# Hybrid encoder layer: the last attention steps, the joint softmax and the first units of the output projection in another order

**Trace summary.** How to read it: one execution, slowest core, us unless ns; L and a number is a source line. 1 busy time by engine, 2 the same in 40 slices (tenths; PEclk the granted TensorE clock), 3 DMA queues, 4 the chain that set the end, 5 groups by cost and what they waited for, 6 DMA issues and landing times. The chain is left out here.

```text
span 1734.6 us, 21678 instructions
## 1 busy us (share of the span) xinstructions
PE 1695.2 (98%) x7949; PEld 1403.1 (81%) x7949; DVE 1121.5 (65%) x1409; ACT 712.0 (41%) x1256; POOL 624.8 (36%) x488
## 2 busy tenths in 40 slices
PE   7999999999999999999999899999999999999997
PEld 6888888888888888887888687788888888888886
DVE  7866665655568784425556767877656566647877
ACT  6433233332444553424434456633333333344453
POOL 3365554543352111118010301446545444345112
PEclk9999999999999999999999899999999999999999
DMA  6232233233853455332110165322343233484362
GB/s 215 68 112 92 92 127 122 91 112 114 309 174 103 150 148 163 118 99 74 50 60 13 57 208 184 108 88 92 98 136 107 91 116 107 148 291 146 98 231 91
DMA packets 160985, 216.98 MB, mean 125 GB/s; under 512 B 12848, under 2 KB 99056, under 8 KB 160880
## 3 DMA queue, kind: packets, MB, share of 16 engines
q1 hardware_dynamic: 153136, 188.73, 34.2%
q10 hardware_dynamic: 6896, 24.19, 4.0%
q0 software_dynamic: 848, 2.69, 0.5%
HBM read 162.09 MB, written 52.95 MB: 124 GB/s over the span
## 5 line engine op out<-in xcount | busy, mean ns | idle before, releaser
L1998 PE MATMUL ps<-xg,ring 128*128 128x512 f32 x1120 | 436.3, 390 | 0.4 <-DVE uu L1258 0.4
L2000 PE MATMUL ps<-xg,ring 128*128 128x512 f32 x1120 | 435.8, 389 | 0.0
L1999 PE MATMUL ps<-xg,ring 128*128 128x512 f32 x1120 | 435.7, 389 | 0.0
L1998 PEld LDWEIGHTS ps<-xg,ring 128*128 128x128 f32 x1120 | 210.2, 188 | 44.6 <-issue 1.5
L1999 PEld LDWEIGHTS ps<-xg,ring 128*128 128x128 f32 x1120 | 210.2, 188 | 43.8
L2000 PEld LDWEIGHTS ps<-xg,ring 128*128 128x128 f32 x1120 | 210.2, 188 | 43.7
L2061 PE MATMUL ps<-ring 128*128 128x512 f32 x616 | 240.3, 390 | 0.8 <-DVE ring L1167 0.8
L2063 PE MATMUL ps<-ring 128*128 128x512 f32 x616 | 239.7, 389 | 0.0
L2062 PE MATMUL ps<-ring 128*128 128x512 f32 x616 | 239.7, 389 | 0.0
L685 ACT ACTIVATE ring<-t_sum 128x512 fp32r<-128x512 f32 x160 | 100.3, 630 | 276.8 <-PE ps L2000 168.4
L1174 DVE TENSOR_TENSOR ring<-raw,ring 128x1024 fp32r<-128x1024 f32 x64 | 82.2, 1284 | 142.5 <-ACT ring L714 128.5
(11 more groups left out here) (218 smaller groups left out, 2787.3 us busy)
## 6 DMA issues: line engine op xcount, KB each, us to landing
st_op<-hd_dram SPq DMA_DIRECT2D x154, 256.0 KB, 2.7
raw<-in_w_gate_dram SPq DMA_DIRECT2D x20, 1024.0 KB, 6.4
raw<-in_w_up_dram SPq DMA_DIRECT2D x20, 1024.0 KB, 5.4
raw<-in_w_in_dram SPq DMA_DIRECT2D x40, 512.0 KB, 3.9
hd_dram<-u_b SPq DMA_DIRECT2D x64, 256.0 KB, 6.3
wd<-in_w_down_dram SPq DMA_DIRECT2D x18, 768.0 KB, 7.2
hd_dram<-hst SPq DMA_DIRECT2D x48, 256.0 KB, 6.3
raw<-in_w_out_dram SPq DMA_DIRECT2D x24, 512.0 KB, 3.6
```

The costliest lines, as they stand in the source:

```text
L1998: pe.matmul(acc, hi[:, a, :], x_hi, start=(a == 0 and not more), stop=False, skip_group_check=more)
L1999: pe.matmul(acc, hi[:, a, :], x_lo, start=False, stop=False, skip_group_check=more)
L2000: mm = pe.matmul(acc, lo[:, a, :], x_hi, start=False, stop=(a == HALF_D - 1), skip_group_check=more)
```

**Old kernel.**

| what | value |
|---|---|
| time, median of 3 runs | 1736.49 us (1735.12 to 1736.8) |
| profiled execution: its time / its span | 1736.42 us / 1734.6 us |
| TensorE (PE) busy | 1695.2 us, 98% of the span |
| VectorE (DVE) busy | 1121.5 us, 65% |
| ScalarE (ACT) busy | 712.0 us, 41% |
| GpSimd (POOL) busy | 624.8 us, 36% |
| mean granted TensorE clock | 0.994 |
| VectorE 128x1024 subtraction (L1174), x64 | mean 1284 ns |

**Reference program.**

```python
x = x + 0.5 * rmsnorm(swiglu(rmsnorm(x, g_ffn1_pre), ...), g_ffn1_post)
h = rmsnorm(x, g_mix_pre)                       # x: 1024 tokens x 1024, f32
z = h @ w_in                                    # -> u (256) | q | k | v (12 heads x 64)
a_pool = pool_mixer(z[..., :256], w_pool_lin, pool_scale)
# three groups of four heads, dilated windows (128,1), (512,4), (2048,16), ALiBi
outs[g], lses[g] = dilated_window_attention(q[g], k[g], v[g], window, dilation, slopes[g])
alpha = softmax(stack(lses), axis=0)            # the joint softmax over the three groups
a_attn = concat(outs[g] * alpha[g])
x = x + rmsnorm(concat(a_pool, a_attn) @ w_out, g_mix_post)
x = x + 0.5 * rmsnorm(swiglu(rmsnorm(x, g_ffn2_pre), ...), g_ffn2_post)
```

**Change tried.**

- The row copies of the statistics of group 1 move forward, into units 18 and 19 of the input projection; the statistics of group 2 are turned in halves, the maxima as soon as they exist. Each group has its own buffer of rows and is turned back in its own step.
- In steps from 19 on, scores come ahead of the values on TensorE, and the maxima ahead of the copy of the values on VectorE.
- Unit 0 of the output projection belongs to the list behind the input projection; the coefficients are turned after it, with the outputs of block 2 between the two turns. The turned blocks use four banks of PSUM (4 to 7) in place of two.
- The outputs are multiplied on VectorE in six pieces of 128x1024 elements, between its other work, and no longer on GpSimd. The high and low parts of the weights have a semaphore of their own.
- `OUT_TURN` puts two of the four transposes of normalized tiles one unit later, and their copies on ScalarE ahead of the next unit's high part.
- The store and the sum of squares of the last token tile come behind the first SiLU of the second feed-forward part on ScalarE.

The diff, cut to its core:

```diff
-STAT_EXP = 6
+STAT_EXP = 7
...
-OUT_NORM, OUT_TURN = (10, 12, 19, 20, 22), (12, 14, 20, 22)
+OUT_NORM, OUT_TURN = (10, 12, 19, 20, 22), (12, 15, 21, 22)
...
-    (18, "mid"): [("step", 15)], (18, "end"): [("step", 16)],
-    (19, "mid"): [("step", 17)], (19, "end"): [("step", 18)],
+    (18, "mid"): [("step", 15)], (18, "end"): [("stat", 12), ("step", 16)],
+    (19, "mid"): [("outw", 0), ("stat", 13), ("step", 17)], (19, "end"): [("stat", 14), ("step", 18)],
...
-AFTER_IN = [("v", 12), ("v", 13), ("step", 19), ("v", 14), ("step", 20), ("v", 15), ("stat", 16), ("step", 21),
-            ("stat", 17), ("stat", 18), ("step", 22), ("stat", 19), ("pool", 20), ("pool", 21),
-            ("step", 23), ("pool", 22), ("pool", 23), ("step", 24), ("stat", 24), ("stat", 25), ("stat", 26), ("stat", 27),
-            ("step", 25), ("nat", 28), ("out", 0), ("step", 26)]
-
-
+AFTER_IN = [("stat", 15), ("v", 12), ("step", 19), ("v", 13), ("pool", 0), ("step", 20), ("v", 14), ("pool", 1),
+            ("step", 21), ("v", 15), ("pool", 2), ("pool", 3), ("step", 22), ("stat", 24), ("stat", 25), ("step", 23),
+            ("nat", 0), ("step", 24), ("stat", 27), ("stat", 28), ("step", 25), ("outx", 0), ("nat", 1), ("step", 26),
+            ("unit", 0)]
+
+SCORES_FIRST = 19
...
+V_NO, POOL_NO = (*range(12), 16, 17, 19, 21), (18, 20, 22, 23)
+STAT_NO = {12: (1, 0, 0), 13: (1, 0, 1), 14: (1, 1, 0), 15: (1, 1, 1), 24: (2, 0, 0), 25: (2, 1, 0), 27: (2, 0, 1), 28: (2, 1, 1)}
+TR_NAT, TR_ROWS, TR_COEF, TR_END = (26, 29), 30, 36, 47
+TURNED_IN = {2: (34, 35), 3: (37, 38), 4: (39, 40), 5: (41, 42), 6: (43, 44), 7: (45, 46)}
+TR_BANK = [4 + b % 4 for b in range(8)] + [7] * 9 + [5, 7, 5, 7, 5, 7, 5, 7, 5, 7, 5, 7, 5] + [6, 7, 4, 5] + [6, 7, 4]\
+    + [5, 6, 7, 4, 5, 6, 7, 4, 5, 6]
+TR_ON_DVE = (1, 3, 5, 7, 9, 11, 16, 21, 26, 28, 29, 35, 36, 38, 42, 46)
+TR_ON_ACT = [b not in TR_ON_DVE for b in range(TR_END)]
...
-        rows_ = over(96, "rows", [HPG, 2, 2, SEQ])
+        rows_ = [over(96, "rows1", [HPG, 2, SEQ]), over(0, "rows2", [HPG, 2, SEQ])]
...
             def first_steps(p):
                 silu_tail(p, X_T, 0)
+                if p:
+
+                    x_store(R_MIX + NT - 1)
+                    sq2(Q_FFN[1] + NT - 1, junk_f[:, :])
...
             def joint_softmax():
                 out_hi(1)
                 act.wait_ge(stat_step, STAT_EXP)
                 e = nat[:, 0, :, :].rearrange("p g n -> p (g n)")
                 act.activation(e, e, ACT.Exp).then_inc(stat_exp, 1)
-                for b in range(TR_ROWS, TR_COEF):
-                    if TR_ON_ACT[b]:
-                        copy_coef_rows(tr_copy, b)
+                hi_proj(OUT_U0 + 2)
+                for b in range(TR_ROWS, TR_ROWS + 4):
+                    copy_coef_rows(tr_copy, b)
                 copy_turned(2)
-                for l in range(3, OUT_UNITS):
+                out_x_hi(2)
+                copy_turned(3)
+                for l in range(4, OUT_UNITS):
+                    out_hi(l - 1)
                     copy_turned(l)
-                    out_hi(l - 1)
-
-            def out_hi(n):
+
+            def out_x_hi(n):
                 tiles = OUT_TILES[n // OUT_UNITS]
                 if n < OUT_UNITS:
-                    for b in (TR_POOL + 2 * n, TR_POOL + 2 * n + 1) if n < 2 else turned_in(n):
+                    for b in POOL_NO[2 * n:2 * n + 2] if n < 2 else TURNED_IN[n]:
                         tr_copied(act, b)
-                hi_proj(OUT_U0 + n, mixT[:, n % OUT_UNITS, tiles[0] * P:(tiles[-1] + 1) * P])
+                act.wait_ge(used, OUT_U0 + n - 2)
+                x = mixT[:, n % OUT_UNITS, tiles[0] * P:(tiles[-1] + 1) * P]
+                act.activation(hs_out[0][:, n % 3, 0:x.shape[-1]], x, ACT.Copy).then_inc(hi_done, 1)
+
+            def out_hi(n):
+                hi_proj(OUT_U0 + n)
+                out_x_hi(n)
...
@@ -1073,12 +1093,12 @@
                 for n in range(3 * OUT_UNITS - 1):
                     if n % OUT_UNITS == OUT_UNITS - 1:
                         evac_mix(n // OUT_UNITS)
-                    if OUT_EARLY <= n + 2 < 3 * OUT_UNITS:
-                        out_hi(n + 2)
                     for i in range(HT):
                         if n == OUT_TURN[i]:
                             x_hi(Q_FFN[1] + i, 6)
                             x_copy(Q_FFN[1] + i, 6)
+                    if OUT_EARLY <= n + 2 < 3 * OUT_UNITS:
+                        out_hi(n + 2)
...
-                for i in range(EARLY, NT):
+                for i in range(EARLY, NT - 1):
...
             def items(todo):
                 for what, n in todo:
                     if what == "step":
@@ -1494,53 +1517,68 @@
                             dve.wait_ge(pT_done, n - 1)
                             c = 1 if n - 2 < 2 * NT else 0
                             dve.tensor_copy(probsT[:, n % 2, c, :], ps[:, 4 + c, :]).then_inc(pT_dve, 1)
+                        if SCORES_FIRST <= n < NTILES:
+                            maxima(n)
                         if 0 <= n - 3 < NTILES:
-                            dve.wait_ge(pv_done, n - 2)
-                            dve.tensor_copy(o_all[:, n - 3, :], ps[:, 6, 0:HPG * HEAD]).then_inc(o_done, 1)
-                        if n < NTILES:
+                            copy_values(n - 3)
+                        if n < SCORES_FIRST:
                             maxima(n)
-                    elif what == "out":
-                        out_lo(n)
-                    elif what != "nat" and not TR_ON_ACT[n]:
-                        (copy_v if what == "v" else copy_stat)(tr_copy, n)
+                    elif what == "outw":
+                        out_w_lo(n)
+                    elif what == "outx":
...
+            def stats_back(k):
+
+                b = TR_NAT[k]
+                dve.wait_ge(tr_done, b + 1)
+                back = ps[:, TR_BANK[b], 0:2 * NT * HPG].rearrange("p (s n) -> p s n", s=2)
+                step(dve.tensor_copy(nat[:, 0, k + 1, :], back[:, 0, :]))
+                dve.tensor_copy(nat[:, 1, k + 1, :], back[:, 1, :]).then_inc(tr_dve, 1)
+
+            def first_stats():
+                dve.wait_ge(smax_done, NT)
                 step(dve.tensor_copy(nat[:, 0, 0, :], m_neg[:, 0:NT * HPG]))
                 dve.wait_ge(exp_done, NT)
                 step(dve.tensor_copy(nat[:, 1, 0, :], den[:, 0:NT * HPG]))
-                dve.wait_ge(tr_done, TR_NAT + 1)
-                back = ps[:, TR_BANK[TR_NAT], 0:4 * NT * HPG].rearrange("p (g s n) -> p g s n", g=2, s=2)
-                for t in (0, 1):
-                    a = dve.tensor_copy(nat[:, t, 1:3, :], back[:, :, t, :])
-                    step(a) if t == 0 else a.then_inc(tr_dve, 1)
-                tr_copied(dve, TR_NAT)
+                stats_back(0)
                 all_steps()
                 step(dve.tensor_tensor(m_all[:, :], nat[:, 0, 0, :], nat[:, 0, 1, :], ALU.min))
+
+            def last_stats():
+                stats_back(1)
                 all_steps()
                 step(dve.tensor_tensor(m_all[:, :], m_all[:, :], nat[:, 0, 2, :], ALU.min))
                 all_steps()
-
-                def each(ap):
-                    return ap.rearrange("p (o n) -> p o n", o=1).to_broadcast([P, NGROUP, NT * HPG])
-
                 step(dve.tensor_tensor(nat[:, 0, :, :], each(m_all[:, :]), nat[:, 0, :, :], ALU.subtract))
                 assert steps[0] == STAT_EXP
-                out_lo(1)
+
+            def joint_softmax():
...
                 dve.tensor_tensor(nat[:, 0, :, :], nat[:, 0, :, :], each(m_all[:, :]), ALU.mult).then_inc(coef_done, 1)
                 dve.wait_ge(coef_done, 1)
                 dve.tensor_copy(coef[:, 0:NT * HPG], nat[:, 0, 0, :]).then_inc(coef_done, 1)
-                for b in range(TR_ROWS, TR_COEF):
-                    if not TR_ON_ACT[b]:
-                        copy_coef_rows(tr_copy, b)
+                dve.wait_ge(coef_done, 2)
+                scale_out(dve, 0, 0).then_inc(scaled, 1)
+                scale_out(dve, 0, 1).then_inc(scaled, 1)
+                out_lo(1)
+                out_w_lo(2)
+                copy_turned(2)
                 tr_copy(TR_COEF, coef[:, NT * HPG:], ps[:, TR_BANK[TR_COEF], 0:2 * NT * HPG])
-                copy_turned(2)
-                for l in range(3, OUT_UNITS):
-                    copy_turned(l)
-                    out_lo(l - 1)
+                tr_copied(dve, TR_COEF)
+                scale_out(dve, 1, 0).then_inc(scaled, 1)
+                out_x_lo(2)
+                copy_turned(3)
+                scale_out(dve, 1, 1).then_inc(scaled, 1)
+                out_lo(3)
+                copy_turned(4)
+                scale_out(dve, 2, 0).then_inc(scaled, 1)
+                out_lo(4)
+                copy_turned(5)
+                scale_out(dve, 2, 1).then_inc(scaled, 1)
+                out_lo(5)
+                copy_turned(6)
+                out_lo(6)
+                copy_turned(7)
+
...
 
-        def scale_out(eng, g):
```

(172 more changed lines are left out.)

76 lines of the change are left out of this document (39 added, 37 removed).

**After the run.** Run time stayed within half a per cent, down by 0.24%.

| | before | changed |
|---|---|---|
| time, median of 9 runs | 1736.49 us (1734.11 to 1736.8) | 1732.14 us (1728.57 to 1733.38) |
| ratio to before, 95% interval | | 0.9976 [0.9967, 0.9985] |
| profiled execution: time / span | 1736.42 / 1734.6 us | 1733.21 / 1731.4 us |

The kernel became faster by 0.24%, 4.35 us by the medians, where 12 us were forecast (1724.5, with a range of 1719 to 1732).

What follows compares the result with a forecast made beforehand. TensorE, busy for 98% of the span, was taken as the bound, through its waits and lower clock. The gains 3 + 1 + 2.5 + 2.5 + 3 = 12 us took 1736.5 to 1724.5 us, between 1719 and 1732.

Steps and rivals of the forecast that it cites:

- TensorE is what counts, by where it waits and by its clock: Whole kernel: TensorE is busy for 98% of the span, so its waits and stretches below full clock decide the time.
- First place: Joint softmax and early output-projection units: 3 us of unit 2's wait, 1 of idle time and 2.5 of clock come back.
- a denser order should return about 1 us of the idle time: 960 to 1000 us: of TensorE's 6.2 us idle, 3.4 outside the longest wait, about 1 us comes back.
- The term for the clock: 960 to 1000 us: the granted clock of 0.87 and 0.88 costs 5.0 us; half, 2.5 us, comes back.
- Its mechanism, GpSimd's products holding up VectorE: Joint softmax: GpSimd's output products and VectorE's subtraction, 3.84 us for 128x256, seemed to have held each other up.
- VectorE has room for most of 7.7 us of products: Six 128x1024 products cost VectorE 7.7 us; its idle 6.2 and 8.6 us in two stretches take most of it.
- Second place: Transposes of normalized tiles: two turns a unit later return 2.5 us of the two waits for y, 3.3 us.
- Third place: Second feed-forward part: the first SiLU ahead of the last sum of squares returns about 3 of 3.7 us of wait.
- a part would return as a later wait: Second feed-forward part: what the SiLU swap does not return of 3.7 us may reappear as a wait for the last tile.
- the way to a slower kernel that was named: Products exposed ahead of the low parts, nothing else back there, SiLU and turns only shift waits: about 1740.6 us; slower: 0.05.

**Why the change brought 4 us and not 12.**

The time fell from 1736.49 to 1732.14 us. The main cause of so small a gain is that the new order made two waits of TensorE for PSUM banks, 3.97 and 3.60 us long and each with a lower clock behind it, which took back most of what it won: with the transposes of one value block written to the other of two PSUM banks (and the blocks behind it, which alternate, the other way round), and the transposes of normalized tiles and their copies at their old places, everything else as changed, the kernel took 1722.49 us, 0.9929 of before [0.9916, 0.9941]. That is 9.65 us less by the medians, or 8.2 us by the ratios (0.9976 less 0.9929, of 1736 us).

**"TensorE is what counts, by where it waits and by its clock": right.** The number of its products is the same in both kernels, and the gains and losses that the traces show are idle stretches and stretches at the lower clock. Its busy time, in which the lower clock is contained, is 1695.2 us in both, so the 3.2 us between the two profiled spans are idle time.

**First place, joint softmax and first units, 6.5 us forecast (3 of the wait of unit 2, 1 of other idle time, 2.5 of clock): 2.9 us came, as a new wait and a lower clock took the rest.** The price read one row wrongly: of the 3.6 us of waits for low parts only 2.8 were unit 2's, the other 0.7 was unit 6's; of the whole, 0.9 us was left in the first units. From unit 0 to unit 6 the changed kernel was 7.2 us quicker, but it reached unit 0 4.3 us later. The step "a denser order should return about 1 us of the idle time" priced only the waits that the old trace shows, and asked of none of the moved pieces whom it would now wait for: this is the step that failed. The statistics of group 1 moved right ahead of the transposes of value block 12 and into the same bank, and their copy out of it is queued on ScalarE behind exponentials that had only just got their scores. TensorE stood for 3.97 us and then ran at its lower level (1.2 GHz; when it did so again at 981 us, products of 128x512 started 0.43 us apart in place of 0.23): 0.83 of the full clock between 940 and 960 us, a stretch at 1.00 before. The term for the clock, half of it or 2.5 us back, failed with it: by the granted clock of the windows, from 960 to 1000 us the clock took 3.6 us in place of 5.0, and from 940 to 960 us 3.4 us in place of nothing. With the banks changed as said, and nothing else, the time fell by 5.8 us, to 1726.3, and in the trace unit 6 started 9.9 us earlier than before the change instead of 2.9.

**Its mechanism, GpSimd's products holding up VectorE: seen, but not what was gained.** With the six products put back on GpSimd, three of VectorE's subtractions of 128x256 took 1.9 to 2.1 us in place of 0.42, and the kernel took 1731.94 us, as with them on VectorE. The Trainium skill, "SBUF — State Buffer", section "Who interferes with whom", says that a VectorE instruction with two SBUF inputs contends with a GpSimd instruction that reads SBUF; the trace agrees, in that only the two-input subtractions were stretched and the copies out of PSUM beside them stayed at 0.68 us. The units were not held up: they started within 0.1 us of the changed kernel's, and VectorE still stood idle for 2.2 us ahead of 999 us (3.7 us in the changed kernel). So the 7.2 us come from the order, the four banks and the smaller pieces together; these were not tried one by one, nor were the three large products of before in the new order.

**"VectorE has room for most of 7.7 us of products": right.** The 1.28 us that the profile of before has for a subtraction of this size were 1.2 for a piece, and with the pieces on GpSimd the time was the same.

**Second place, two transposes one unit later, 2.5 us back: wrong in sign.** The waits of 3.3 us for the normalized tiles did go. But they came back under other names: the third transposed tile now came one unit before the fourth and not two, both in banks 6 and 7, and VectorE's reading of it stood behind six instructions: 3.60 us of wait, a 1.2 us wait of unit 17, and a clock of 0.92 in the 20 us behind. From unit 6 to the next stage it took 81.6 us, 78.4 before and 77.5 with the old places: the change lost 3.2 us there, and undoing it, together with the order of ScalarE's copies, gave 4.1 us (1728.04 us). The failed step is that moving a consumer later was taken to remove a wait, without its distance to the next user of its banks.

**Third place, the SiLU ahead of the last sum of squares, 3 us: right.** The stage became 3.5 us shorter in the trace; undone in the kernel that is rid of both new waits it cost 3.1 us in the stage and 4.1 us by the medians (1726.55 against 1722.49), of which a part can be a clock that differed ahead of the stage. Undone alone it measured 1.2 us, with an interval that overlaps the changed kernel's; why so little stays open. That a part would return as a later wait came true too: 1.7 us of wait for the first low part of a weight stand behind it.

The kernel without the two new waits took 1722.49 us beside 1734.82 us of before, 12.3 us less, which is close to the 12 us of the forecast, but partly by luck: in its profiled execution unit 6 started 11.6 us earlier than before where 6.5 were forecast for the first place, and the second place, at its old order, gave 0.9 us and not 2.5. Of the way to a slower kernel that was named, the exposed products on VectorE did not occur; that moving the transposes only shifts their waits did, and the stretch became 3.2 us longer. The wait for a bank ahead of value block 12 was not named. The range ended at 1732 us and the time is 1732.14.

**What to carry to other kernels.**

When work moves in a static order, list for every moved piece that writes a shared bank who empties the bank last and what stands ahead of that copy in the copying engine's queue; the waits of the old trace show only what can be won. Here another order of two banks for short transposes, with no instruction moved, was worth more (5.8 us) than the change as a whole (4.35 us). A wait of TensorE is to be priced with the lower clock behind it: 2.8 us of wait fewer gave 5.8 us.

**What the hardware showed beside it.**

- The clock that followed the same wait was not the same each time. The changed kernel and the one with the transposes of normalized tiles put back run the same instructions up to 986 us. With a wait of 3.97 and 3.98 us at 951 us, the first had a clock of 0.83 between 940 and 960 us and 0.74 between 975 and 986, the second 0.91 and 1.00. The spread of the changed kernel's runs goes along with their mean clocks: 0.996 in the quickest (1728.57 us), 0.993 in the slowest (1733.38 us).

The changed kernel, then the one with the transposes back, 975 to 986 us:

```profile
975.00:986.00 11.00, 11.00 (x69) 9.08 (x69) 8.23 (x19) 4.03 (x7) 1.17 (x2) 0.74 0.42 127
```

```profile
975.00:986.00 11.00, 10.83 (x96) 9.50 (x94) 10.18 (x22) 5.69 (x12) 1.16 (x2) 1.00 0.50 153
```

- In the changed kernel the load of the SiLU's table took 1.28 us, and the SiLU started 0.02 us behind it; the square that follows, and the copies behind it up to the next SiLU, needed no other load. The Trainium skill, "ScalarE: Activation LUTs", section "What ACT_TABLE_LOAD costs", gives 1283 ns for the load and about 1380 ns of drain beside it: the first agrees, the second is not seen here, and the measurement decides.
- GpSimd took 2.2 to 2.4 us for a piece of 128x1024 (8.89 us for four, 4.87 for two), VectorE 1.2 us (2.36 for two).
